# Key norms reduced feature-major, and the rwkv output made token-major, in a two-layer hybrid network on one core

## What was changed

Key norms: `kk_sum` now adds with a 128x8 indicator matrix as weights, so that the sums stand as 8 heads by 512 tokens; the root, the bound and the reciprocal act on 8x512, and `kk_inv` spreads them by one product with an 8x128 indicator matrix for each group of heads. ScalarE first stores the scaled key and then squares it, and `key_part` multiplies that stored key. Two of the four groups of decay exponentials move from loop step 6 to 5, the root behind the others; `kk_inv` and `sub` move one slot later. VectorE's order and the distribution of the substitution steps are changed with them. Rwkv output: the operands of all matmuls of `y` are swapped, so that tokens come out on partitions; `y_tok` and one of the two drains go. Left out of the diff here: the declarations of `kkraw` and the removal of the old `kk_norm` and of `y_turned`.

```diff
@@ -96,6 +96,8 @@
         ("reset", reset),
         ("heads", np.stack([_i // 64 == 0, _i // 64 == 1], 1)),
 
+        ("to_head", np.concatenate([np.arange(8)[None, :] == 2 * f + _row // 64 for f in range(4)], 1)),
+        ("from_head", np.concatenate([_row == 2 * f + _col // 64 for f in range(4)], 1)),
     ]
     return common + odd, even
 
@@ -228,7 +230,7 @@
 
     behind = {0: [("norm", 2), ("norm_tok",)], 1: [("turn", ("dt",))], 3: [("lora", 0), ("lora", 1)],
               4: [("lora", 2), ("lora", 3), ("a_cum",)], 6: [("kk_sum",)],
-              7: [("kk_inv", f) for f in range(4)], 8: [("sub", 0)], 9: [("sub", 1), ("sub", 2)], 10: [("sub", 3)],
+              8: [("kk_inv", f) for f in range(4)], 9: [("sub", 0)], 10: [("sub", 1), ("sub", 2)], 11: [("sub", 3)],
               13: [("bonus",)], 14: [("a_turn",)],
               17: [("x_tok", n) for n in range(NT)], 19: [("ssd_front", 0)], 21: [("ssd_back", 0), ("ssd_front", 1)],
               23: [("ssd_back", 1), ("ssd_front", 2)], 25: [("ssd_back", 2), ("ssd_front", 3)],
@@ -283,14 +285,11 @@
         if more:
             yield from low_merge(n + 1)
             yield "s_rw", n
-            yield "y_tok", n
             yield "rk_tok", n + 1
             yield "rb_tok", n + 1
             yield from halves("p_high", n + 1)
             yield from products(n + 1, 2, 3)
             yield from halves("t_high", n + 1)
-        else:
-            yield "y_tok", n
 
 
 STAGE_AT = 13056
@@ -661,6 +660,7 @@
         decay_s = cut(arena, tail, 4, T)
         mats_rk = decay_s
         sub_tok = cut(arena, tail + 4 * T, SUB, SUB)
+        kk_norm = cut(arena, tail + 4 * T, T)
         cum_now = cut(y_t, 0, 4, T)
         cum_exp = cut(y_t, 4 * T, 4, T)
         dt_f = cut(y_t, 0, T)
@@ -1182,22 +1180,14 @@
                         o = free(pe, "kk_sum")
                         for f in range(4):
                             pe.wait_ge(S["kk_sq"], f + 1)
-                            for t in range(NT):
-                                c = 8 * t + 2 * f
-                                ins = mm(o[:, c:c + 2], kk_sq[:, f, t * P:(t + 1) * P], const("heads"),
-                                         start=True, stop=True)
+                            ins = mm(o[0:8, :], const("to_head")[:, 8 * f:8 * f + 8], kk_sq[:, f, :],
+                                     start=(f == 0), stop=(f == 3))
                         close(ins, "kk_sum")
                     elif kind == "kk_inv":
                         f = n
                         pe.wait_ge(S["kk_inverted"], 1)
-                        o = free(pe, "kk_inv", f)
-                        for t in range(NT):
-                            for par in range(2):
-                                hh = 2 * f + par
-                                ins = mm(o[64 * par:64 * par + 64, t * P:(t + 1) * P],
-                                         kk_norm[:, t, hh:hh + 1].to_broadcast([P, 64]), ident,
-                                         start=True, stop=True, skip_group_check=True)
-                        close(ins, "kk_inv", f)
+                        close(mm(free(pe, "kk_inv", f), const("from_head")[0:8, f * P:(f + 1) * P], kk_norm[0:8, :],
+                                 start=True, stop=True), "kk_inv", f)
                     elif kind == "sub":
                         f = n
                         pe.wait_ge(S["parted"], f + 1)
@@ -1385,25 +1375,23 @@
                         for f in range(4):
                             c = slice(f * P, (f + 1) * P)
                             if n:
-                                mm(o[:, c], s_rw[:, n % 2, c], raw[:, f, rtok], start=(f == 0), stop=True,
+                                mm(o[:, c], raw[:, f, rtok], s_rw[:, n % 2, c], start=(f == 0), stop=True,
                                    skip_group_check=True)
                             for par in range(2):
                                 hh = 2 * f + par
-                                mm(o[64 * par:64 * par + 64, c], v_tok[:, n, hh * 64:hh * 64 + 64], mats[:, 2, par, f, :],
-                                   start=(n == 0 and f == 0), stop=True, skip_group_check=True)
+                                c = slice(hh * 64, hh * 64 + 64)
+                                mm(o[:, c], mats[:, 2, par, f, :], v_tok[:, n, c], start=(n == 0 and hh == 0), stop=True,
+                                   skip_group_check=True)
                         drained(pe, "u", n)
                         for par in range(2):
                             drained(pe, "mats", n, 3, par)
                         for f in range(4):
-                            c = slice(f * P, (f + 1) * P)
                             for par in range(2):
                                 hh = 2 * f + par
-                                ins = mm(o[64 * par:64 * par + 64, c], neg_u[:, hh * 64:hh * 64 + 64],
-                                         mats[:, 3, par, f, :], start=False, stop=True, skip_group_check=True)
+                                c = slice(hh * 64, hh * 64 + 64)
+                                ins = mm(o[:, c], mats[:, 3, par, f, :], neg_u[:, c], start=False, stop=True,
+                                         skip_group_check=True)
                         close(ins, "y", n)
-                    elif kind == "y_tok":
-                        drained(pe, "y", n)
-                        turn(item, [y_turned[:, f, :] for f in range(4)])
                     else:
                         drained(pe, "rk_tok", n)
                         drained(pe, "rb_tok", n)
@@ -1721,7 +1709,9 @@
             def key_squares(f):
 
                 act.wait_ge(S["mixed"], 2 + f)
-                A(kk_sq[:, f, :], raw[:, 4 + f, 1:], ACT.Square, scale=col_b("rw_k_k", f)).then_inc(S["kk_sq"], 1)
+                A(kk_s[:, f, :], raw[:, 4 + f, 1:], ACT.Copy, scale=col_b("rw_k_k", f)).then_inc(S["kkraw"], 1)
+                act.wait_ge(S["kkraw"], f + 1)
+                A(kk_sq[:, f, :], kk_s[:, f, :], ACT.Square).then_inc(S["kk_sq"], 1)
 
             def gates_of(f):
 
@@ -1802,24 +1792,27 @@
                 if j == 4:
                     gates_of(2)
                     gates_of(3)
+                if j == 5:
+                    decay_exps(0)
+                    decay_exps(1)
                 if j == 6:
-                    o = full(act, "kk_sum")
-                    A(kk_norm.rearrange("p n c -> p (n c)"), o[:, 0:32], ACT.Sqrt).then_inc(free_sem("kk_sum"), 1)
-                    for f in range(4):
-                        decay_exps(f)
+                    decay_exps(2)
+                    decay_exps(3)
                     A(e_s, e_a, ACT.Exp, scale=-DECAY_K).then_inc(S["scales"], 1)
                     act.wait_ge(S["acum_args"], 1)
                     A(ea, acum[:, 0, :], ACT.Exp)
                     A(dec, acum[:, 2, :], ACT.Exp)
                     A(ds_, dsx, ACT.Exp).then_inc(S["acum_exps"], 1)
-                if j == 8:
+                    o = full(act, "kk_sum")
+                    A(kk_norm[0:8, :], o[0:8, :], ACT.Sqrt).then_inc(free_sem("kk_sum"), 1)
+                if j == 9:
                     sub_blocks(0, 0)
                     sub_blocks(0, 1)
-                if j == 9:
+                if j == 10:
                     for f in (1, 2):
                         sub_blocks(f, 0)
                         sub_blocks(f, 1)
-                if j == 10:
+                if j == 11:
                     sub_blocks(3, 0)
                     A(mask_r[:, 0:P], ident, ACT.Copy)
                     A(mask_r[:, P:2 * P], const("add_st"), ACT.Copy).then_inc(S["mask_ready"], 1)
@@ -1914,14 +1907,11 @@
                 if n == 0:
                     ssm_squares(0)
                     ssm_squares(1)
-                if n:
-                    full(act, "y_tok", n - 1)
-                drain(y_turned.rearrange("p f t -> p (f t)"), "y", n)
+                drain(y_rw[:, n, :], "y", n)
                 if n == 0:
                     ssm_squares(2)
                     ssm_squares(3)
                     A(gss, gss, ACT.Sqrt, scale=1.0 / 256, bias=eps[:, 0:1]).then_inc(S["s_root"], 1)
-                drain(y_rw[:, n, :], "y_tok", n)
                 if n + 1 < NT:
                     high_merge(n + 1)
                 if n + 2 < NT:
@@ -2368,9 +2358,7 @@
             def key_part(f):
 
                 o = full(dve, "kk_inv", f)
-                dve.wait_ge(S["mixed"], 2 + f)
-                V.scalar_tensor_tensor(out=kk_s[:, f, :], in0=raw[:, 4 + f, 1:], scalar=col_b("rw_k_k", f), in1=o,
-                                       op0=ALU.mult, op1=ALU.mult).then_inc(free_sem("kk_inv", f), 1)
+                V.tensor_tensor(kk_s[:, f, :], kk_s[:, f, :], o, ALU.mult).then_inc(free_sem("kk_inv", f), 1)
                 drained(dve, "kk_inv", f)
                 drained(dve, "a", f)
                 dve.wait_ge(S["k_gained"], f + 1)
@@ -2420,24 +2408,25 @@
             running_decay(3)
             take_staged(5)
             shift(5)
```

(44 more changed lines are left out.)

## The computation

```python
kk = kh * rw_k_k.reshape(RW_HEADS, RW_HEAD_DIM)                       # kh: (1, 512, 8, 64)
kk = kk / jnp.maximum(jnp.sqrt(jnp.sum(kk * kk, axis=-1, keepdims=True)), 1e-12)
kh = kh * (1.0 + (ah - 1.0) * rw_k_a.reshape(RW_HEADS, RW_HEAD_DIM))

def rwkv7_scan(r, w, k, v, kk, kka):
    def step(S, inp):
        r_t, w_t, k_t, v_t, kk_t, b_t = inp
        sa = jnp.einsum('bhvk,bhk->bhv', S, kk_t)
        S = S * w_t[:, :, None, :] - sa[..., None] * b_t[:, :, None, :] + v_t[..., None] * k_t[:, :, None, :]
        return S, jnp.einsum('bhvk,bhk->bhv', S, r_t)

yr = rwkv7_scan(rh, decay, kh, vh, kk, kk * ah)
yr = head_layernorm(yr, RW_LN_EPS).reshape(bsz, T, RW_W) * rw_ln_w + rw_ln_b
bonus = (jnp.sum(rh * kh * rw_r_k, axis=-1, keepdims=True) * vh).reshape(bsz, T, RW_W)
y_rw = ((yr + bonus) * g)
```

## The kernel as it stood

| | |
|---|---|
| median of 3 runs | 1360.07 us (1354.01 to 1360.57) |
| profiled execution: its time, its span | 1360.57 us, 1358.4 us |
| TensorE matmuls (PE) busy | 1300.2 us, 96% |
| TensorE weight loads (PEld) busy | 1041.8 us, 77% |
| VectorE (DVE) busy | 568.1 us, 42% |
| ScalarE (ACT) busy | 536.7 us, 40% |
| GpSimd (POOL) busy | 659.7 us, 49% |
| mean granted TensorE clock | 0.981 |
| chain that ended last | PE 83%, DVE 9%, ACT 4%, issue 2% |
| VectorE busy, 690 to 780 us of the span | 86.0 of 90 us |
| VectorE busy, 675 to 690 us of the span | 6.8 of 15 us |

### One profiled run, no edit

One profiled execution on the slowest core, in us unless ns is written; L12 is line 12 of the kernel. 1 busy time (PEld: TensorE's weight loads), 2 busy tenths in 40 slices (PEclk: granted clock), 3 DMA queues, 4 the chain that ended last, 5 costly groups with the idle time before them and its releaser, 6 DMA issues.

```text
span 1358.4 us, 18265 instructions
## 1 busy us (share of the span) xinstructions
PE 1300.2 (96%) x6685; PEld 1041.8 (77%) x6685; DVE 568.1 (42%) x913; ACT 536.7 (40%) x880; POOL 659.7 (49%) x810
## 2 busy tenths in 40 slices
PE   5999978999999999999989899899999999999997
PEld 3877756788888888887767677788878888888886
DVE  4438665421221211244689955477531121121233
ACT  5335664341331322435662524753442232231332
POOL 4653224565554555565344534212555555554553
PEclk9999988999999999999989899899999999999999
DMA  9322101333333333333212221000333333333331
GB/s 276 82 77 76 48 16 47 94 93 93 93 93 93 93 93 93 94 92 93 62 48 76 79 62 47 1 2 1 93 93 94 93 93 93 93 93 93 94 91 62
DMA packets 198036, 108.87 MB, mean 80 GB/s; under 512 B 4570, under 2 KB 195280, under 8 KB 197968
## 3 DMA queue, kind: packets, MB, share of 16 engines
q1 hardware_dynamic: 197552, 107.88, 27.8%
q0 software_dynamic: 416, 0.07, 0.0%
HBM read 105.83 MB, written 2.10 MB: 79 GB/s over the span
## 4 chain that ended last, share of the span: by engine, by line
PE 83%; DVE 9%; ACT 4%; issue 2%; DMA 0%; POOL 0%; DVEq 0%; SPq 0%; ACTq 0%
PE ps L904 23%; PE ps L905 23%; PE ps L906 23%; PE ps L891 2%; DVE arena L2346 1%; PE ps L945 1%; PE ps L1305 1%; PE ps L946 1%; PE ps L947 1%; DVE arena L2464 1%; DVE y_mix L2467 1%; DVE relu L2330 1%; PE ps L1062 1%; PE ps L1093 1%; PE ps L1379 1%
## 5 line engine op out<-in xcount | busy, mean ns | idle before, releaser
L810 POOL TENSOR_TENSOR w_lo<-raw_w,w_hi 128x256 fp32r<-128x256 f32 x760 | 617.9, 844 | 589.6 <-ACT w_hi L1458 589.6
L1458 ACT ACTIVATE w_hi<-raw_w 128x1024 fp32r<-128x1024 f32 x190 | 201.1, 1058 | 533.1 <-PE ps L906 422.8
L904 PE MATMUL ps<-hn_hi,w_hi 128*128 128x512 f32 x880 | 357.4, 406 | 2.7 <-POOL w_lo L810 1.8
L906 PE MATMUL ps<-hn_hi,w_lo 128*128 128x512 f32 x880 | 349.4, 397 | 0.0
L905 PE MATMUL ps<-hn_lo,w_hi 128*128 128x512 f32 x880 | 349.2, 397 | 0.0
L904 PE MATMUL ps<-hid_hi,w_hi 128*128 128x512 f32 x576 | 227.6, 395 | 0.0
L906 PE MATMUL ps<-hid_hi,w_lo 128*128 128x512 f32 x576 | 227.5, 395 | 0.0
L905 PE MATMUL ps<-hid_lo,w_hi 128*128 128x512 f32 x576 | 227.5, 395 | 0.0
L904 PEld LDWEIGHTS ps<-hn_hi,w_hi 128*128 128x128 f32 x880 | 166.4, 189 | 49.8 <-issue 8.3
L905 PEld LDWEIGHTS ps<-hn_lo,w_hi 128*128 128x128 f32 x880 | 166.5, 189 | 41.7 <-issue 2.9
L906 PEld LDWEIGHTS ps<-hn_hi,w_lo 128*128 128x128 f32 x880 | 166.0, 189 | 40.7
(11 more groups left out here) (392 smaller groups left out, 1277.0 us busy)
## 6 DMA issues: line engine op xcount, KB each, us to landing
raw_w<-in_w_up SPq DMA_DIRECT2D x64, 512.0 KB, 4.0
raw_w<-in_w_down SPq DMA_DIRECT2D x64, 512.0 KB, 4.0
raw_w<-in_o_w_in SPq DMA_DIRECT2D x27, 512.0 KB, 3.8
raw_w<-in_e_w_in SPq DMA_DIRECT2D x19, 512.0 KB, 3.8
raw_w<-in_e_w_out SPq DMA_DIRECT2D x8, 512.0 KB, 3.4
raw_w<-in_o_w_out SPq DMA_DIRECT2D x8, 512.0 KB, 3.5
rwkv_raw<-in_x SPq DMA_DIRECT2D x4, 512.0 KB, 8.6
out<-arena SPq DMA_DIRECT2D x8, 256.0 KB, 2.9
```

Source lines behind the costliest of these rows:

```text
L810: nc.gpsimd.tensor_tensor(w_lo[:, n % CUT, ks], raw_w[:, n % RING, ks], w_hi[:, n % CUT, ks].bitcast(F32), ALU.subtract).then_inc(w_cut, 1)
L904: mm(o, a_hi, b_hi, start=(k == 0), stop=False)
L906: ins = mm(o, a_lo, b_hi, start=False, stop=(k == KT - 1))
L1458: A(w_hi[:, n % CUT], raw_w[:, n % RING], ACT.Copy).then_inc(w_high, 1)
```

## On the chip

The edit cost 0.6% of the run time.

The changed kernel takes 1368.86 us (median of 12 runs, 1360.61 to 1371.11) against 1360.16 us (12 runs, 1354.01 to 1362.59): slower, ratio 1.006 with a 95% interval of 1.0043 to 1.0078, or about 8 us. The execution that was profiled took 1362.57 us and is among the shortest of the changed kernel, while the one shown of before took 1360.57 us, near its median. The two spans, 1360.8 and 1358.4 us, therefore understate the loss; what follows compares stretches, not spans. Of 43 executions of the changed kernel 12 lie between 1360.6 and 1363.8 us, with a mean granted clock of 0.982 to 0.985, and 31 between 1367.8 and 1371.1 us, with 0.978 to 0.982. The trace is of one of the 12, so where the others spend the extra time at the lower clock is not seen.

A forecast was written before the change was run, and what follows sets the result against it. TensorE was taken to bound most of the program, with VectorE pacing it from slot 8 to the xs transposes. Norms -3 us and output +1 us gave 1360 - 3 + 1 = 1358 us; predicted 1357.5 us, range 1351 to 1363.5 us.

The forecast's parts named there:

- The reciprocal: Key norms, between the root and `kk_inv`: going from 128x32 to 8x512 adds about 3.3 us, as time follows row length.
- VectorE's hole of 8.58 us: VectorE's idle time before the shift of staged tile 6; most of the added 3.3 us was to fall into it.
- TensorE's wait: TensorE's 4.46 us wait for the first `sub`: moves to `kk_inv` and stays near 4 to 5 us.
- TensorE's work for the norms: TensorE's own work for the key norms: stays nearly equal.
- Three substitution steps fewer: VectorE before the last convolution: about 3.6 us off the 3.16 us wait and the time before it.
- The wide weights of `y`: Rwkv output, 128-column weights: `y` grows by about 1.6 us in chunk 0, 0.5 us in each later; net +1 us.
- dropping the turn: Rwkv output, without `y_tok`: gives back a third of 1.31 us each, plus a mostly hidden turn and wait in the last chunk.
- The net of -3 us for the norms: Key norms and their new order, hidden reciprocal and fewer substitution steps together: 3 us faster.
- The opposite case named in the prediction: Reciprocal not hidden: `kk_inv` stalls TensorE 3 us more, delaying the xs transposes; larger `y` adds 2 us: 1365 us.

## Afterwards

### Why the prediction was wrong

**The main cause.** The change makes the kernel about 8 us slower because laying the key norms out as 8x512 costs more than the new order of the work gains. The new order alone took 1349.85 us, 9.9 us less than before (ratio 0.9927). The order together with the 8x512 norms took 1367.3 us (1.0048). The 8x512 layout with its extra work thus costs 1.21% of 1360 us, or 16.5 us. The swapped output matmuls alone cost about 1.5 us more (1.0011, interval 0.9996 to 1.0025).

**Where the layout's cost arises.** Traces of the two key norm kernels, counted from the opening norm product of layer 1, show the first `sub` at 67.05 us with the order alone and at 78.75 us with the 8x512 norms, 11.7 us later. The parts, each from a run:

- 2.5 us: the 8x512 reciprocal. Putting a multiplication in its place, which leaves out the inversion of the norms, let `kk_inv` start 2.5 us earlier, although the comparison of whole times (1.0047 against 1.0048) shows no clear gain.
- 3.2 us: `kk_inv` starts that much later even without the reciprocal (60.78 against 57.62 us). Ahead of it lie four more ScalarE passes of 0.63 us, a wait of TensorE of 1.5 us for the last of them at `kk_sum`, a root of 0.59 instead of 0.20 us and a bound of 0.94 instead of 0.72 us. Which of these carries how much was not separated.
- 4.65 us: the contraction of `kk_inv` over 8 rows. With zero weights up to all 128 rows and the same wait of 5.7 us, `kk_inv` took 5.25 instead of 7.19 us and the slot behind it ran at full clock. Counted from the start of `kk_inv`, the clock stayed at the lower level for about 12.7 us with 8 rows and 3.2 us with 128 (an estimate from the granted clock of 5 us windows); half of the difference, 4.8 us, is what the lower clock costs a busy TensorE, and 4.65 us was measured. In the complete changed kernel the same edit brought `sub` forward by 3.6 us (9.9 and about 2.9 us at the lower clock, half of the difference 3.5 us) and the time from 1368.86 to 1362.49 us (ratio from 1.006 to 1.0032).
- 1.4 us: what is left, mostly `kk_inv` at 5.25 us, partly at the lower clock, against 3.71 us for the narrow form.

Each of these figures comes from a pair of single traces. The complete changed kernel is the same as the kernel with the 8x512 norms up to here, and its first `sub` starts at 77.50 instead of 78.75 us, because its clock came back 2.8 us sooner after `kk_inv` began; the list is good to about that difference of 1.25 us.

The other 16.5 - 11.7 = 4.8 us are not placed. The two traces differ by 13.3 us at the end, 1.6 us more than at `sub`. The rest is the difference between single traces and whole sets of runs. The runs of the 8x512 kernels fall into a shorter and a longer group, some 7 us apart: the changed kernel has 12 executions of 1360.6 to 1363.8 us with a mean granted clock of 0.982 to 0.985, and 31 of 1367.8 to 1371.1 us with 0.978 to 0.982. The longer ones thus spend more time at the lower clock; in which stretch was not traced for that kernel.

**Step by step.**

- The reciprocal was to take 3.35 us, since its time follows the row length. Right: it took 3.34 us on 8 partitions, against 0.35 us for 128x32, and the same 8x512 tile took 0.83 us when it was multiplied instead. By the Trainium skill, VectorE: DVE Perf Modes, section "First, the fixed hardware budget", the reciprocal runs as an iterative divide with a repeat count of 8. The trace agrees that it costs more than a multiplication, here four times as much; no run here shows the repeat count.
- Most of the reciprocal was to fall into VectorE's hole of 8.58 us. Wrong. The hole was VectorE waiting for ScalarE, and the new order shortened it by itself (to 3.48 us in the trace of the order alone, 5.57 us with the 8x512 norms). The reciprocal comes behind that wait, on the path to `kk_inv`, so its length went straight to TensorE.
- TensorE's wait was only to move from `sub` to `kk_inv` and to stay near 4 to 5 us. This failed in both directions. With the new order and the narrow norms it shrinks from 4.46 to 0.45 us; with the 8x512 norms it is 5.72 us.
- TensorE's work for the norms was to stay nearly equal. This was the largest single part of the loss that the forecast put at nothing. It was costed without a fall of the clock. `kk_inv` was granted 0.50 of the clock and took 7.19 us instead of 3.71 us, and the next slot began at 0.43 us per matmul instead of 0.24 us. In the kernel before, too, the clock fell in the stretch of the 4.46 us wait for `sub` (0.60 between 685 and 690 us), and the new order alone has full clock there. The prediction priced waits by their length alone and left this second part out. By the Trainium skill, TensorE: Matmul & The Clock Gate, section "What's actually happening", the clock is set by how busy TensorE has recently been. The traces agree in that the clock falls within these waits. The runs here add that behind the same wait it comes back sooner with a 128-row product than with an 8-row one; why is open.
- Three substitution steps fewer were to take about 3.6 us off the way to the last convolved tile. Not tested by itself. With the order alone the wait there stayed at 3.21 us (3.16 before), and the xs transposes came 6.8 us earlier. How that divides between the steps, VectorE's shorter hole, the shorter wait of TensorE and the full clock was not separated.
- The wide weights of `y` were to cost 1.6 us in chunk 0 and 0.5 us in each later one, and dropping the turn to give back 0.44 us each, net +1 us. Right within the noise. From its first `rhs` to that of the next chunk, chunk 0 takes 20.95 us, against 19.56 us where the old form ran at full clock (1.4 us more, so `y` grew there by 1.8 us before the 0.44 us of the turn), the later chunks 21.6 to 21.7 against 21.5 us. From the first `rhs` to the output projection the traces show 76.5 against 75.6 us with the output part alone, and its time measured +1.5 us.
- The net of -3 us for the norms was therefore the term that failed: it measured +6.5 us, as the sum of -9.9 us and +16.5 us. The opposite case named in the prediction, a reciprocal that is not hidden and costs TensorE 3 us, went the right way, but the reciprocal carries only 2.5 of the 11.7 us by which the 8x512 norms delay `sub`, and the 1365 us of that case lie below the 1368.86 us measured.

### What to carry to other kernels

Price a wait of TensorE with what follows it: read the granted clock in the windows behind the wait, and cost the next matmuls at the level that stands there. A product that contracts over a few rows can cost more right behind a wait than a full one of the same columns (7.19 against 5.12 to 5.25 us here); zero weights up to 128 rows are then worth a try. When a change mixes a new order with a new layout, run each alone: here one was worth -9.9 us and hid inside a kernel that was 8 us slower.

### What the runs showed of the hardware

With the same wait of 5.7 us ahead, in two pairs of kernels, eight 512-column float32 matmuls took 7.19 us with 8 rows and 5.12 to 5.25 us with 128 rows. The granted clock in the second 5 us window from `kk_inv` on was 0.50 to 0.53 with 8 rows and 1.00 with 128 rows. A wait of 2.22 us at the same place left the clock at full, one of 3.22 us did not; as the forms of `kk_inv` differ between those two runs, the length of the wait alone is not shown to be what decides.
